# A hybrid decoder layer: other instruction orders ahead of the attention, and output-projection matmuls gathered behind each group's end

### What is the reference?

```python
h = rms_norm(x, norm_g)
lru_x, lru_z, q, k_c, v_c, k_s, v_s, k_w, v_w, nsa_z, gates = split(h @ w_in)
lru = rg_lru(causal_dwconv(lru_x), ...) * silu(lru_z)        # 512 channels, a scan over tokens
q, k_s, k_w = per-head rms norms                              # 8 heads of 64, 2 key/value groups
kc, vc = compress_blocks(k_c), compress_blocks(v_c)           # 127 compressed keys
o_c = softmax(q kc - alibi) vc                                # and from it the top 8 blocks of 64
o_s = softmax over the selected blocks; o_w = softmax over a window of 512
nsa = (g0*o_c + g1*o_s + g2*o_w) * silu(nsa_z)
out = x + concat(lru, nsa) @ w_out
```

### Which lines change?

The tensor order spreads the later tz jobs between the recurrence gates GA and puts two of the eight fillers ahead of the gates, two behind. ScalarE's list moves the last TZ ahead of EA, and the sigmoid of the branch gates (SG) from the attention's start to behind LN. VectorE's list moves XB ahead of the last fillers. GpSimd's list moves the small casting loads (CP) behind load 0, load 5 behind the first four casts and load 3 behind the first IX. The norms lag by one instead of two. There are eight probability buffers instead of six. `attn_slots` gives a step up to two sets of products, but none in the step behind a group's end; a step without products may hold four output matmuls, one with one set holds one, one with two none, and at least two while more than 16 wait. Some dates move.

```diff
@@ tensor_order
+    o += [("MM", "tz", i, 0) for i in range(4)]
     for tg in range(1, 4):
-        o += [("MM", "tz", i, 0) for i in range(4 * tg - 4, 4 * tg)]
...
-        f = f[4:]
+        o += f[4:6]
         for c in range(4):
-            o += [("GA", c, tg)] + f[c:c + 1]
-    o += [("MM", "tv", i, 0) for i in range(12, 16)] + [("MM", "tz", i, 0) for i in range(12, 16)]
+            o += [("GA", c, tg), ("MM", "tz", 4 * tg + c, 0)]
+        o += f[6:8]
+    o += [("MM", "tv", i, 0) for i in range(12, 16)]
...
-    for n in range(26):
+    for n in range(25):
...
-        if n >= 2:
-            o.append(("NS",) + NORMS[n - 2])
+        if n >= 1:
+            o.append(("NS",) + NORMS[n - 1])
@@ scalar_order
-    o += [("EA", c, 3) for c in range(4)] + [("LN", c, 3) for c in range(4)]
     o += [("TZ", i) for i in range(12, 16)]
+    o += [("EA", c, 3) for c in range(4)] + [("LN", c, 3) for c in range(4)] + [("SG",)]
...
-        if n >= 2:
-            o.append(("NR",) + NORMS[n - 2])
+        if n >= 1:
+            o.append(("NR",) + NORMS[n - 1])
@@ vector_order
-    o = [("XB", 0)] + [("CV", c, 0) for c in range(4)]
+    o = [("XB", 0)] + [("CV", c, 0) for c in range(4)] + [("XB", 1)]
...
-        o += [("XB", tg), ("CV", 0, tg), ("CV", 1, tg), ("SC", 0, p)]
-        o += f[0:1] + [("CV", 2, tg), ("SC", 1, p)] + f[1:2] + [("CV", 3, tg)] + f[2:4] + [("SC", 2, p), ("SC", 3, p)] + f[4:]
+        o += [("CV", 0, tg), ("CV", 1, tg), ("SC", 0, p)]
+        o += f[0:1] + [("CV", 2, tg), ("SC", 1, p)] + f[1:2] + [("CV", 3, tg)] + f[2:4] + [("SC", 2, p), ("SC", 3, p)] + f[4:6]
+        o += [("XB", tg + 1)] * (tg < 3) + f[6:]
@@ gpsimd_order
-    o = [("W", 0), ("XC", 0, 0), ("W", 4)] + [("XC", c, 0) for c in range(1, 4)] + [("IX", c, 0) for c in range(4)]
+    o = [("W", 0), ("CP",), ("XC", 0, 0), ("W", 4)] + [("XC", c, 0) for c in range(1, 4)] + [("W", 5)]
+    o += [("IX", c, 0) for c in range(4)] + [("W", 3)]
...
-            if tg == 1 and c == 0:
-                o += [("W", 5), ("W", 3)]
@@
-N_PT = 6
+N_PT = 8
@@ attn_slots
-        u = units[s_n] if s_n < n_units and s_n - pv_n <= LAG else None
+        u = units[s_n] if s_n < n_units and s_n - pv_n < N_PT - 1 else None
...
-        pv = units[pv_n] if pv_n < n_units and (pv_n < s_n - LAG or (held and pv_n < s_n)) else None
-        if pv and pv["last"] and pv["grp"] > N_T and owner[pv["grp"] - N_T] not in freed:
-            pv = None
-        for k in range(4 if pv is None or pv["first"] else 1):
+        mine = []
+        while len(mine) < 2 and pv_n < s_n:
+            pv = units[pv_n]
+            if pv["first"] and t < pv_from:
+                break
+            if not held and s_n - pv_n <= LAG:
+                break
+            if pv["last"] and pv["grp"] > N_T and owner[pv["grp"] - N_T] not in freed:
+                break
+            mine.append(pv)
+            pv_n += 1
+            if pv["last"]:
+                pv_from = t + 2
+                break
+        for k in range(max((4, 1, 0)[len(mine)], 2 * (len(fill) > 16))):
...
-                    om_from = t + 3
+                    om_from = t + 2
...
-                    at(t + 5, ("TR", p))
-                    at(t + 7, ("OMS", p))
+                    at(t + 7, ("TR", p))
+                    at(t + 9, ("OMS", p))
```

More of the change, by code:

```diff
@@ L154, in scalar_order @@
         p = tg - 1
-        o += [("TZ", i) for i in range(4 * tg - 4, 4 * tg)]
+        o += [("TZ", i) for i in range(4 * p, 4 * p + 4)]
         o += [("EA", 0, p), ("EA", 1, p), ("BA", 0, tg), ("EA", 2, p), ("BA", 1, tg), ("EA", 3, p), ("BA", 2, tg), ("LN", 0, p),
@@ L183, in vector_order @@
         f = [("KC",) + j[1:] if j[0] == "kc" else ("TV", j[1]) for j in fillers(tg)]
-        o += [("XB", tg), ("CV", 0, tg), ("CV", 1, tg), ("SC", 0, p)]
-        o += f[0:1] + [("CV", 2, tg), ("SC", 1, p)] + f[1:2] + [("CV", 3, tg)] + f[2:4] + [("SC", 2, p), ("SC", 3, p)] + f[4:]
+        o += [("CV", 0, tg), ("CV", 1, tg), ("SC", 0, p)]
+        o += f[0:1] + [("CV", 2, tg), ("SC", 1, p)] + f[1:2] + [("CV", 3, tg)] + f[2:4] + [("SC", 2, p), ("SC", 3, p)] + f[4:6]
+        o += [("XB", tg + 1)] * (tg < 3) + f[6:]
     o += [("TV", i) for i in range(12, 16)] + [("SC", c, 3) for c in range(4)] + [("C0",)]
-    for n in range(2, 26):
-        o.append(("NR",) + NORMS[n - 2])
+    for n in range(1, 25):
+        o.append(("NR",) + NORMS[n - 1])
         if n == 5:
@@ L253, in attn_slots @@
     owner = {u["grp"]: (u["pos"], u["kind"]) for u in units}
-    t = s_n = pv_n = om_from = 0
+    t = s_n = pv_n = om_from = pv_from = 0
     while pv_n < n_units or due or fill:
@@ L283, in attn_slots @@
                     slots.append(("OE", om[1], om[2]))
-                    om_from = t + 3
+                    om_from = t + 2
                     if om[2] == 1 and om[1] + 2 < 16:
                         at(t + 4, ("XL", om[1] + 2))
-        if pv:
-            pv_n += 1
+        for pv in mine:
             slots.append(("PV", pv))
@@ L838, in scalar_program @@
                     act.activation(KCR, KCR, AF.Exp, scale=-0.5)._wait_ge(*a_kcr.to(1)).then_inc(a_kcr.sem, 1)
+                elif o[0] == "SG":
+                    act.activation(SG[:, :], SG[:, :], AF.Sigmoid)._wait_ge(*v_tv.to(32)).then_inc(a_gt.sem, 1)
                 elif o[0] == "TZ":
@@ L993, in gpsimd_program @@
         def gpsimd_program(pool):
-            for dst, src in ((wab, wa_d), (wib, wi_d), (posb[:], pos_d), (w2kb[:], w2k_d), (w2vb[:], w2v_d)):
-                pool.dma_start(out=dst, in_=src).then_inc(d_cp.sem, 16)
             pool.memset(vtok[:, :], 1.0).then_inc(g_ms.sem, 1)
@@ L1012, in gpsimd_program @@
                     pool.dma_start(out=wst[b][:, 0:8 * n], in_=w_in[:, 8 * c0:8 * (c0 + n)]).then_inc(d_w[b].sem, 16)
+                elif o[0] == "CP":
+                    for dst, src in ((wab, wa_d), (wib, wi_d), (posb[:], pos_d), (w2kb[:], w2k_d), (w2vb[:], w2v_d)):
+                        pool.dma_start(out=dst, in_=src).then_inc(d_cp.sem, 16)
                 elif o[0] == "W1":
```

1 line of the change is left out of this document (removed).

### What did one profiled run look like?

How to read it: one execution, slowest core, us unless ns; L and a number is a source line. 1 busy time by engine, 2 the same in 40 slices (tenths; PEclk the granted TensorE clock), 3 DMA queues, 4 the chain that set the end, 5 groups by cost and what they waited for, 6 DMA issues and landing times.

```text
span 601.3 us, 10091 instructions; the slowest of 8 cores (592.6 to 601.3 us)
## 1 busy us (share of the span) xinstructions
PE 464.9 (77%) x3613; PEld 234.2 (39%) x3613; DVE 269.9 (45%) x600; ACT 383.2 (64%) x489; POOL 234.0 (39%) x208
## 2 busy tenths in 40 slices
PE   1559359779699997886676797888789797888875
PEld 0113124243253473332243354444445454445431
DVE  3474376986763002223423436355453544534422
ACT  3276476588284326778777496677768786787830
POOL 4024544565397710000205326053533525355330
PEclk9988688899698998999588698799989998999989
DMA  8884710000834010212910010220212220112223
GB/s 170 213 206 113 140 34 1 1 2 0 140 71 90 0 37 1 41 40 52 178 60 1 2 63 9 71 71 37 71 37 71 72 71 26 60 58 72 71 71 140
DMA packets 11373, 40.04 MB, mean 67 GB/s; under 512 B 1942, under 2 KB 2326, under 8 KB 10398
## 3 DMA queue, kind: packets, MB, share of 16 engines
q1 hardware_dynamic: 8414, 29.05, 15.5%
q0 software_dynamic: 2912, 10.34, 10.6%
HBM read 39.77 MB, written 8.39 MB: 80 GB/s over the span
## 4 chain that ended last, share of the span: by engine, by line
PE 48%; DVE 19%; ACT 16%; issue 9%; POOL 4%; DMA 3%; SPq 0%; DVEq 0%; ACTq 0%; POOLq 0%
PE ps L606 12%; PE ps L704 7%; PE ps L723 7%; PE ps L601 5%; PE ps L757 5%; DVE A L952 5%; PE ps L702 4%; ACT A L850 4%; DVE catT L884 2%; DMA A<-xg 2%; POOL A L1069 2%; DVE small L946 1%; ACT T L816 1%; POOL A L1054 1%; DVE small L947 1%
## 5 line engine op out<-in xcount | busy, mean ns | idle before, releaser
L850 ACT ACTIVATE A<-ps 128x1024 bf16<-128x1024 f32 (+1 forms) x222 | 211.7, 1035 | 76.1 <-PE ps L704 43.3
L606 PE MATMUL ps<-A 128*128 128x512 bf16 x512 | 127.6, 405 | 28.3 <-DVE catT L884 9.8
L723 PEld LDWEIGHTS ps<-vtok,A 128*128 128x128 bf16 x1648 | 79.5, 101 | 90.8 <-issue 54.3
L723 PE MATMUL ps<-vtok,A 128*128 128x65 bf16 x1648 | 87.7, 198 | 30.3 <-DVE A L952 29.0
L606 PEld LDWEIGHTS ps<-A 128*128 128x128 bf16 x512 | 50.5, 102 | 101.1 <-issue 58.5
L704 PE MATMUL ps<-A 128*128 128x512 bf16 x272 | 85.4, 397 | 5.5 <-DVE A L978 3.0
L1054 POOL TENSOR_SCALAR_AFFINE_SELECT A<-A 128x1024 bf16<-128x1024 bf16 x44 | 47.5, 1090 | 97.7 <-ACT A L850 97.6
L757 PE MATMUL ps<-A,catT 128*128 128x512 bf16 x128 | 45.5, 405 | 3.5 <-DVE catT L990 3.5
L702 PE MATMUL ps<-A 68*128 68x512 bf16 x140 | 45.4, 409 | 1.4 <-ACT A L850 0.6
L990 DVE TENSOR_TENSOR catT<-catT,ps 128x512 f32<-128x512 f32 x32 | 21.9, 684 | 49.9 <-PE ps L757 49.7
L757 PE MATMUL ps<-A 128*128 128x512 bf16 x128 | 40.8, 385 | 0.0
(11 more groups left out here) (102 smaller groups left out, 609.6 us busy)
## 6 DMA issues: line engine op xcount, KB each, us to landing
A<-xg SPq DMA_DIRECT2D x16, 512.0 KB, 9.7
catT<-xn SPq DMA_DIRECT2D x16, 512.0 KB, 3.5
y<-catT SPq DMA_DIRECT2D x16, 512.0 KB, 2.7
A<-w_in POOLq DMA_DIRECT2D x5, 1024.0 KB, 9.9
A<-w_out POOLq DMA_DIRECT2D x1, 2048.0 KB, 19.7
A<-A SPq DMA_DIRECT2D x6, 256.0 KB, 2.9
A<-w1k POOLq DMA_DIRECT2D x1, 1024.0 KB, 10.5
A<-w1v POOLq DMA_DIRECT2D x1, 1024.0 KB, 15.7
```

Of the source, the lines that this page charges most:

```text
L606: mm = pe.matmul(bank, wv[:, kc, off:off + 128], xb[kc][:, tgs(tg)], start=(kc == 0), stop=(kc == 7))
L723: mm = pe.matmul(OB[:, g * 512 + j * 65:g * 512 + (j + 1) * 65], P[:, c0:c0 + 128], vtok_v[:, 0 if u["kind"] == "s" else 1, u["kt"], g, :] ...
L850: act.activation(PT[u["idx"] % N_PT][ks, :], SB[u["idx"] % 2][ks, :], AF.Exp, scale=0.125)._wait_ge(*p_s.to(u["idx"] + 1)).then_inc(a_e.se ...
```

### How long did it take before?

| | us |
|---|---|
| median of 3 runs | 600.63 (599.19 to 628.34) |
| the profiled execution, its own time | 602.38 |
| its span, slowest core (7) | 601.3 |
| spans of all cores | 592.6 to 601.3 |
| TensorE busy | 464.9 (77%) |
| ScalarE busy | 383.2 (64%) |
| VectorE busy | 269.9 (45%) |
| GpSimd busy | 234.0 (39%) |

### What did the forecast say?

ScalarE's exponentials were taken as the attention's floor (206 us), with 81 us above it from late TensorE. Savings of 9.8 (projections), 14 (norms), 33 (attention) and 8.3 (tail), 65.1 in sum, took 602.4 to 537 us, range 510 to 570.

### Did it help?

Faster: a run takes 6.5% less time than it did.

The changed kernel took 560.33 us (median), the kernel before 599.2 beside it on the same chip: a ratio of 0.9353, 95% interval 0.9306 to 0.9400. Executions in which one die ran at a lower clock and several per cent longer are left out of these times and ratios and of those that follow. The profiled execution took 559.84 us with a span of 558.7. The forecast was 537 in a range of 510 to 570: the sign and the range held, but 23 us of the 65 expected did not come. The number is that of rival 1 (560).

The account below looks back on a forecast made before the run.

Parts of the forecast that it names:

- rival 1: Attention: waits move to other places in VectorE's and GpSimd's in-order queues, so it gains only 10 us; 560 us, 17%.
- Projections: Before the z products: value weights load earlier (8 us), gates moved (4.5), later load of next weights (-2.7); 9.8 us saved.
- norms: Normalisations: with a lag of one norm, the period falls to TensorE's 1.95 us from 2.49; 14 us saved.
- tail: Behind the last score pair: two half rows of output remain instead of five; 8.3 us saved, 17 us instead of 26.
- The empty step: Attention, group ends: two score pairs before the next products cut TensorE's evacuation waits from 38 to about 16 us.
- The start: Attention's first seven steps, until the first selection is through: 14.2 us against 6.5 at the pace, 7.7 above.
- Transposes and what is late next: Attention sum's fourth item: transposes 4, selections 3 x 2, output copies 2 x 1 us; 12 us above ScalarE's pace.
- The signs given for "wrong": TensorE waits for selection or output copies above 12 us, z products waiting for ScalarE, or attention matmuls at 0.26 us.
- The likeliest case: Whole kernel: the forecast of 537 us, with 33 us gained in the attention; 516 to 556 us, 62%.
- Rivals 2: Attention: ScalarE's one-pair lead absorbs the leftover waits, so it takes 226 us; 509 us in all, 10%.
- rival 3: Matmuls slow to 0.267 us as TensorE fills; attention gains 7 us, norms lose 10 of their 14; 573 us, 8%.
- Rival 4: Attention: empty steps idle TensorE, its clock falls to the lower level and stays; slower, 627 us, 3%.

Follow-up runs that it names:

- Orders only: The four written-out engine orders of the change with the attention planner and six probability buffers of the kernel before: 579.6 us, 0.966 of before.
- window groups ahead: lead and dates with window groups also one position ahead, two ahead of the first selected group, selection transposes at six steps: 542.1 us, 0.904 of before.
- lead and dates: Changed kernel with compressed groups two positions ahead, selection transposes seven steps behind instead of four, shared-bank users three steps apart: 539.3 us, 0.900 of before.
- the spare matmuls: Changed kernel with score pairs that nobody reads filling TensorE's three longest pauses, at positions 2, 4 and 6: 558.8 us, 0.932 of before.
- the order alone: Changed kernel with each compressed group two positions ahead, one at a time, transpose dates unchanged and no spacing in the shared bank: 559.4 us, 0.932 of before.

### Why was the prediction right or wrong?

**Projections, norms, tail: right, to about 2 us.** Expected 9.8, 14 and 8.3. Of the projections' 9.8, 7.8 had come by the z products, and the load of the z weights was late next, as named. From there to the first score pair it was 15.4 where 14 were expected, so the first score pair came 23.2 us sooner (24); the tail is 16.9 us (17). Orders only, the first two by themselves, gave 20.2.

**The empty step: right.** Evacuation waits were to fall from 38 to about 16; they fell to 10.4. Without the empty step they are 37.9 and the run is 25.0 us longer.

**The start: right in size.** 7.7 us above the pace forecast, a gap of 6.9 seen. "Nothing in the order shortens this chain" was too strong: window groups ahead fill the gap, though the run got no shorter by it.

**Transposes and what is late next: the step that failed.** "With transposes 4, selections 3 x 2 and output copies 2 x 1 I take 12 us." The 8 us of waits in it measured 23.7, and the cause was the one named, VectorE's queue in order. Two things were mis-sized. First, the terms: the selections' 6 us measured 7.2, the output copies' 2 measured 3.2, but the transposes, taken at 0.25 each without any wait, stood 13.3 us (9.2 + 4.1) in ten waits. I looked only at selections whose copy stands directly ahead of their own score pair, and not at what VectorE has to do between a top-k and its transpose. From position 3 on both planners put three score pairs between the two; at position 2 the new one puts one, where the old one put three, as a step in which the selected group isn't ready issues no score pair. At position 4 VectorE works 4.6 us for these three score pairs (344.24, where the top-k starts, to 348.85). At its end stands the copy of the output transposes, which the old list has ahead of the evacuation. The signs given for "wrong", over 12 us of such waits, came true. Second, I took a wait at its length; behind those at positions 4 and 6 the clock fell, and at position 4 the next steps took 1.7 us. In the changed kernel, 21.6 us of 340 to 520 ran at the lower level; since such time does half the work, that is an estimate of up to 10.8 us lost, where TensorE is what is late. With 15.1 us of waits less and 5.6 more for the evacuation, lead and dates should give some 20 us. They give 20.1, but that agreement shows little: the spare matmuls took half of the slow time away (0.97 for 0.94) and gave 2.0 us instead of 5.4, while between the cores of the run with the order alone 0.03 to 0.04 of the clock go with 4 to 6 us. How the 20.1 divides between waits and clock stays open.

**The likeliest case or rival 1?** Rival 1 says that the waits move, by VectorE's and GpSimd's queues in order, and the attention gains its 10 alone. It was given 17%, and it happened, 10.5 us; the forecast's own mechanism did not carry the number, which lies in the range because the range takes in this rival. Its argument "against" (VectorE has idle time before nearly each) is a mean over the stage; at a compressed group's end VectorE has none for three us and more (345.82 to 348.85 above). With lead and dates, where the fourth item's waits are near the 8 us of the sum (8.6), ScalarE's idle time is 47.1 us (forecast 48) and the run 539.3 (537). That is another list than the one summed, so it supports the other terms and doesn't test them.

**Rivals 2 to 4.** None happened. The norms' matmuls keep 0.215 (eight in 1.94 us with one square sum). The slow stretch of the z stage that rival 3 went by, 0.86, was on cores 6 and 7 of the kernel before alone (0.81 from 182 to 194 us); the other six show 1.00 from 174 to 194, two of them on the same die. So what the prediction quotes of the Trainium skill, a limiter that takes a whole die, agrees with this stretch on two cores of four only; the measurement decides. Rival 4's clock did act, but in short stretches behind pauses, not throughout.

### What carries over to other kernels?

Where work is moved behind a wait, look at what the other engine's queue holds at that moment, operation by operation, not at its idle time over the stage. Two fixes of one chain may each leave the run where it is and together give 20 us, so try them together before dropping either, and look at all cores: the slowest one can hide what a fix gives on the others. Look at the clock behind a pause of TensorE, too: the same pause cost 3.1 us more on one core than on another. And hold a planner's "four steps later" against the work that the other engine has in these steps.

### What did the runs show of the hardware that I had not expected?

The small operations of an evacuation stretch beside GpSimd. L960 multiplies 128 x 8 numbers and mostly takes 0.17 us; here, in the changed kernel, VectorE and then GpSimd:

```profile
300.14 0.20 DVE L959 RECIPROCAL small<-small 128x8 f32<-128x8 f32 x1
300.38 1.08 DVE L960 TENSOR_TENSOR small<-small,SG 128x8 f32<-128x8 f32 x1
```
```profile
300.35 2.13 POOL L1068 TENSOR_SCALAR_AFFINE_SELECT A<-A 128x1024 bf16<-128x1024 bf16 x2
```

It starts 0.03 us behind a mask and ends as the first of the two masks (1.07 each) does. L974 took 1.03 at 307.73 instead of 0.23. Of the 48 executions of L960 14 last over 0.3 us; all of them run beside a GpSimd operation and end within 0.05 us of its end. The Trainium skill, "SBUF — State Buffer", "SBUF: two separate sides", says that an operation of VectorE with two SBUF inputs and one of GpSimd that reads SBUF share a port pair that the first to start holds for its whole length. By that rule, the trace agrees. At a group's end it adds up to 0.9 us to the chain that TensorE waits for.

The attention also begins at the lower level in all these kernels: TensorE's clock is 0.50 in the changed kernel from 264 to 281 us, behind a pause of 4.07 us at the stage's border.
